# Key blocks of the products ahead: split into rounded parts and rests during the attention, and multiplied as three products

### What is the reference?

```python
x = x + concat(fox_attention, mla_attention) @ w_o
h2 = rmsnorm(x, g_ffn)
q  = (h2 @ w_pq), normalised per head
s1, s2 = q[:128] @ sub_keys[0], q[128:] @ sub_keys[1]      # per head, 128 keys each
v1, i1 = top_k(s1, 16);  v2, i2 = top_k(s2, 16)
sv, si = top_k(v1[:, None] + v2[None, :], 16)
e  = i1[si // 16] * 128 + i2[si % 16]
g  = softmax(sv)
a  = einsum('tkd,td->tk', peer_u[e], h2)
x  = x + einsum('tk,tkd->td', gelu(a) * g, peer_v[e])
y  = rmsnorm(x, g_final)
```

### What does the change do?

Five things change. (1) During the attention, the 16 key blocks of the products ahead are loaded, rounded by ScalarE, their rests made by VectorE, and both parts stored to HBM; the loads of the output weights' first part and of the rows wait for that. (2) A product ahead loads both parts and is made of three float32r products. (3) The rests of the dense rows (hl) are made by GpSimd during the choices of group X, and their rounding (hh) by ScalarE there too, instead of at the end of the later stage. (4) The norm of the last tile comes after the first gates; the transposed choices use a third bank. (5) At the start the loads and the splitting go by halves (rows and weights), four outputs each get their first half of the products first, and ScalarE does one small Copy ahead of the data.

The third tile of x2X is moved through HBM, since its place holds the rests.

```diff
+PIECE = 1024
+PIECES = AHEAD
+SPLIT_SLOTS = 3
+        def piece_at(n):
+            p = 2 * (n // 3) + n % 3
+            return p if n % 3 < 2 and p < PIECES else None
...
             yield "start", 0
+            yield from one_ahead(1)
             yield from gates(2)
...
(SyncE, start)
-            for n in range(2):
+            for n, loaded in enumerate((wr_first, wr_loaded)):
                 k = slice(n * KD // 2, (n + 1) * KD // 2)
                 ld(hT[:, k], t_in["xT"][:, k]).then_inc(x_loaded[n], 16)
-            for n, loaded in enumerate((wr_first, wr_loaded)):
-                k = slice(n * KD // 2, (n + 1) * KD // 2)
                 ld(wr[:, k], t_in["wr"][:, k]).then_inc(loaded, 16)
...
(SyncE, attention)
-            sp.wait_ge(s_done, 1)
-            load_out_weights(0, range(4))
-            load_rows(0)
+            for p in range(PIECES + 2):
+                if p >= 2:
+                    sp.wait_ge(piece_rest, p - 1)
+                    sp.wait_ge(piece_stored, 32 * (p - 2))
+                    for half, parts in zip((piece_hi, piece_lo), key_parts):
+                        ld(parts[p - 2], half[(p - 2) % SPLIT_SLOTS][:].bitcast(F32)).then_inc(piece_stored, 16)
+                if p < PIECES:
+                    ld(piece[p % SPLIT_SLOTS][:], t_in["peer_uT"][STEPS * p]).then_inc(piece_loaded[p % 2], 16)
+                if p == 5:
+                    load_out_weights(0, range(1, 4))
+            sp.wait_ge(piece_stored, 32 * PIECES)
+            load_out_weights(0, range(1))
+            load_rows(0)
...
(ScalarE: after exponentials(n) and copy_transposed(n - 2) of a unit)
+                if piece_at(n_) is not None:
+                    round_piece(piece_at(n_))      # one Copy, 128 x 1024
...
(VectorE: after row_max(n), normalise(n - 1), copy_out(n - 4) of a unit)
+                if n_ >= 1 and piece_at(n_ - 1) is not None:
+                    p = piece_at(n_ - 1)
+                    low_part(piece_lo[p % SPLIT_SLOTS][:], piece[p % SPLIT_SLOTS][:], piece_hi[p % SPLIT_SLOTS][:], piece_rounded,
+                             p + 1, piece_rest)
...
(GpSimd, last pair of group X)
+                if pair == PH // 2 - 1:
+                    pool.wait_ge(pq_done, PH)
+                    for t in range(TD):
+                        cols = slice(t * P, (t + 1) * P)
+                        pool.wait_ge(hh_ready, t + 1)
+                        nc.gpsimd.tensor_tensor(hl[:, :, cols], GR[0].h2T[:, :, cols], hh[:, :, cols].bitcast(F32),
+                                                ALU.subtract).then_inc(hl_ready, 1)
...
(SyncE, later stage)
                         load_ahead(x + 1)
+                        if x >= AHEAD - BEHIND:
+                            load_ahead_rests(x + 1)
                     sp.wait_ge(ahead_copied, x + 1)
                     ld(ahead[x], aout[:]).then_inc(ahead_stored, 16)
+                    if x < AHEAD - BEHIND:
+                        load_ahead_rests(x + 1)
...
(TensorE, multiply_ahead)
                 for k in range(KD):
-                    last = mm(ahead_bank(a), ua[a % 2][:, k], GR[0].h2T[:, k], start=(k == 0), stop=(k == KD - 1))
+                    mm(ahead_bank(a), ua[a % 2][:, k], hh[:, k], start=(k == 0), stop=False)
+                    mm(ahead_bank(a), ua[a % 2][:, k], hl[:, k], start=False, stop=False)
+                pe.wait_ge(ual_loaded[rest_slot(a)], 16 * rest_count(a))
+                for k in range(KD):
+                    last = mm(ahead_bank(a), ual[rest_slot(a)][:, k], hh[:, k], start=False, stop=(k == KD - 1))
...
(VectorE)
             norm(TD)
-            norm(TD + 1)
...
                     if x < TURNS:
                         make_gates(x)
+                    if x == 0:
+                        norm(TD + 1)
...
             dve.wait_ge(ahead_done, AHEAD)
-            for t in range(TD):
-                low_part(hl[:, :, cols], GR[0].h2T[:, :, cols], hh[:, :, cols], hh_ready, t + 1, hl_ready)
```

More of the change, by code:

```diff
@@ L236, in peer_step_kernel @@
         eidx = tile("eidx", [P, TG * SEL], U32)
+        piece = [tile(f"piece{k}", [P, PIECE], at="x2X", skip=8 * PIECE * k) for k in range(SPLIT_SLOTS)]
+        piece_lo = [tile(f"piece_lo{k}", [P, PIECE], F32R, at="x2X", skip=8 * PIECE * k) for k in range(SPLIT_SLOTS)]
+        piece_hi = [tile(f"piece_hi{k}", [P, PIECE], F32R, at="x2X", skip=8 * PIECE * k + 4 * PIECE) for k in range(SPLIT_SLOTS)]
         gT, i1T, i2T = (tile(n, [P, NTD], at="selT", skip=4 * NTD * k) for k, n in enumerate(("gT", "i1T", "i2T")))
@@ L258, in peer_step_kernel @@
         dots, gelu, wts = (tile(n, [P, PER, GROUP], at="dgw", skip=32 * (k + 1)) for k, n in enumerate(("dots", "gelu", "wts")))
-        ua = [tile(f"ua{k}", [P, KD, P], at=("ub0", "uh0")[k]) for k in range(2)]
+        ua = [tile(f"ua{k}", [P, KD, P], F32R, at=("ub0", "uh0")[k]) for k in range(2)]
+        ual = [tile("ual0", [P, KD, P], F32R, at="x2X", skip=8 * D), tile("ual1", [P, KD, P], F32R, at="wpqY1", skip=4 * D)]
+        x2_third = tile("x2_third", [P, D], at="wpqY1")
         aout, gah = tile("aout", [P, NTD]), tile("gah", [P, 2, NTD])
@@ L265, in peer_step_kernel @@
         ahead = nc.dram_tensor("first_products", [AHEAD, P, NTD], F32, kind="Internal").ap()
+        key_parts = [nc.dram_tensor(n, [AHEAD, P, D], F32, kind="Internal").ap() for n in ("keys_rounded", "keys_rests")]
+        third_rows = nc.dram_tensor("third_rows", [P, D], F32, kind="Internal").ap()
         ps = ctx.enter_context(nc.psum_tensor("ps", [P, 8, 512], F32))
@@ L304, in peer_step_kernel @@
         hh_ready, hl_ready = sem("hh_ready"), sem("hl_ready")
+        piece_loaded, piece_stored = [sem("piece_loaded0"), sem("piece_loaded1")], sem("piece_stored")
+        piece_rounded, piece_rest = sem("piece_rounded"), sem("piece_rest")
+        third_moved = sem("third_moved")
+        ual_loaded = [sem("ual_loaded0"), sem("ual_loaded1")]
         gap_ready, gap_exp, topk_done = sem("gap_ready"), sem("gap_exp"), sem("topk_done")
@@ L325, in peer_step_kernel @@
             sem(n) for n in ("dots_done", "gelu_done", "wts_ready", "half_done", "acc_done"))
-        ss3_ready, rt4_ready, y_ready, y_stored = (
-            sem(n) for n in ("ss3_ready", "rt4_ready", "y_ready", "y_stored"))
+        y_ready, y_stored = sem("y_ready"), sem("y_stored")
         act_chain, dve_chain, pool_chain = sem("act_chain"), sem("dve_chain"), sem("pool_chain")
@@ L352, in probabilities, with rest_slot, rest_count @@
             return prob[:, (2 * n + x) % 6] if n < FIRST else probS[:, x]
+        def piece_at(n):
+            p = 2 * (n // 3) + n % 3
+            return p if n % 3 < 2 and p < PIECES else None
+        def rest_slot(a):
+            return 0 if a < AHEAD - BEHIND else (a - AHEAD + BEHIND) % 2
+        def rest_count(a):
+            return sum(rest_slot(e) == rest_slot(a) for e in range(a + 1))
         def late_query_cols(h):
@@ L511, in load_out_weights @@
                     ld(GR[g].w_o[k][:], t_in["w_o"][:, 2 * k:2 * k + 2]).then_inc(wo_loaded, 16)
-            sp.wait_ge(s_done, 1)
-            sp.wait_ge(qs_ready, 3)
-            sp.wait_ge(ncs_ready, 1)
-            load_out_weights(0, range(4))
+            for p in range(PIECES + 2):
[7 more added lines that the diff above has]
+                if p == 5:
+                    sp.wait_ge(s_done, 1)
+                    sp.wait_ge(qs_ready, 3)
+                    sp.wait_ge(ncs_ready, 1)
+                    load_out_weights(0, range(1, 4))
+                    ld(gffn[:], t_in["gffn"]).then_inc(gffn_loaded, 16)
+            sp.wait_ge(piece_stored, 32 * PIECES)
+            load_out_weights(0, range(1))
             load_rows(0)
-            ld(gffn[:], t_in["gffn"]).then_inc(gffn_loaded, 16)
             sp.wait_ge(o_copied, PAIRS)
@@ L530, in _ @@
             load_out_weights(1, range(2))
+            ld(third_rows, GR[0].x2[:, 2]).then_inc(third_moved, 16)
             for h in range(2, PH):
@@ L539, in _, with load_ahead, load_ahead_rests @@
             load_values(PH - 1)
+            def load_ahead(a):
+                ld(ua[a % 2][:].bitcast(F32).rearrange("p k e -> p (k e)"), key_parts[0][a]).then_inc(ua_loaded[a % 2], 16)
+            def load_ahead_rests(a):
+                ld(ual[rest_slot(a)][:].bitcast(F32).rearrange("p k e -> p (k e)"), key_parts[1][a]).then_inc(ual_loaded[rest_slot(a)], 16)
             sp.wait_ge(pv_done, ALL)
             load_rows(1)
+            load_ahead(0)
+            sp.wait_ge(third_moved, 16)
+            load_ahead_rests(0)
             load_query_weights(1, 0)
@@ L571, in first_loads @@
                     load_gates(slice(0, 1), slice(0, 1), q)
-            def load_ahead(a):
-                ld(ua[a % 2][:].rearrange("p k e -> p (k e)"), t_in["peer_uT"][STEPS * a]).then_inc(ua_loaded[a % 2], 16)
-            load_ahead(0)
             for stage_, x in later():
@@ L580, in _ @@
                     load_query_weights(1, x + 2)
```

(78 more changed lines are left out.)

### What did one profiled run look like?

One profiled execution on the slowest core, in us unless ns is written; L12 is line 12 of the kernel. 1 busy time (PEld: TensorE's weight loads), 2 busy tenths in 40 slices (PEclk: granted clock), 3 DMA queues, 4 the chain that ended last, 5 costly groups with the idle time before them and its releaser, 6 DMA issues.

```text
span 1802.7 us, 27572 instructions
## 1 busy us (share of the span) xinstructions
PE 1714.2 (95%) x8865; PEld 1411.8 (78%) x8865; DVE 1549.6 (86%) x3230; ACT 714.6 (40%) x1189; POOL 1071.4 (59%) x776
## 2 busy tenths in 40 slices
PE   5998989999889999989999999999999999999997
PEld 5884654666477877668988898898889889888986
DVE  3318642499987988979999999999999999999999
ACT  5315640223144434334344334434443433444443
POOL 0004000035464764668887888888888888888883
PEclk9999999999889999999999999999999999999999
DMA  8122112433144546499999999999999999999997
GB/s 326 47 68 98 45 74 103 132 126 112 54 161 150 207 160 209 140 407 413 418 416 418 418 416 418 417 418 417 418 417 416 418 417 418 417 418 418 416 418 300
DMA packets 174412, 526.45 MB, mean 292 GB/s; under 512 B 18672, under 2 KB 56624, under 8 KB 170384
## 3 DMA queue, kind: packets, MB, share of 16 engines
q0 software_dynamic: 73728, 268.47, 36.7%
q1 hardware_dynamic: 75856, 232.05, 33.3%
q10 hardware_dynamic: 24768, 25.17, 4.0%
HBM read 491.63 MB, written 33.98 MB: 292 GB/s over the span
## 4 chain that ended last, share of the span: by engine, by line
DVE 33%; PE 25%; issue 16%; POOL 13%; DMA 6%; ACT 5%; POOLq 1%; DVEq 0%; ACTq 0%; SPq 0%
DVE ubuf L1865 8%; POOL ubuf L707 7%; POOL vbuf L707 6%; DMA ubuf<-in_peer_u,ix 5%; PE ps L1300 4%; DVE x2Y L1886 4%; PE ps L1404 4%; PE ps L1347 3%; DVE ul L1477 3%; DVE x2Y L1890 3%; PE ps L1269 2%; PE ps L1100 2%; PE ps L1102 2%; PE ps L1101 2%; ACT ga L1047 1%
## 5 line engine op out<-in xcount | busy, mean ns | idle before, releaser
L707 POOL DMA_INDIRECT ubuf<-in_peer_u,ix x256 | 430.9, 1683 | 111.1 <-issue 100.3
L707 POOL DMA_INDIRECT vbuf<-in_peer_v,ix x256 | 370.0, 1445 | 78.1 <-issue 78.1
L1865 DVE SCALAR_TENSOR_TENSOR ubuf<-ubuf,h2Y 128x1024 f32<-128x1024 f32 x256 | 303.4, 1223 | 3.4 <-DMA ubuf<-in_peer_u,ix 3.4
L1451 PE MATMUL ps<-hh,uh 128*128 128x384 f32 x896 | 301.1, 336 | 4.3 <-DVE hl L1477 4.3
L1452 PE MATMUL ps<-hl,uh 128*128 128x384 f32 x896 | 301.9, 337 | 0.0
L1433 PE MATMUL ps<-vh,acth 128*128 128x512 f32 x768 | 243.2, 397 | 7.5 <-DVE actl L1477 7.3
L1433 PE MATMUL ps<-vl,acth 128*128 128x512 f32 x768 | 241.0, 395 | 0.0
L1433 PE MATMUL ps<-vh,actl 128*128 128x512 f32 x768 | 240.8, 394 | 0.0
L1451 PEld LDWEIGHTS ps<-hh,uh 128*128 128x128 f32 x896 | 169.0, 189 | 9.8 <-issue 4.9
L1455 PE MATMUL ps<-hh,ul 128*128 128x384 f32 x896 | 175.1, 337 | 0.0
L1452 PEld LDWEIGHTS ps<-hl,uh 128*128 128x128 f32 x896 | 168.9, 188 | 4.8
(11 more groups left out here) (364 smaller groups left out, 2992.5 us busy)
## 6 DMA issues: line engine op xcount, KB each, us to landing
vb<-in_peer_v SPq DMA_DIRECT2D x129, 512.0 KB, 6.6
ub<-in_peer_uT SPq DMA_DIRECT2D x113, 512.0 KB, 7.0
gbuf<-gate_matrix SPq DMA_DIRECT2D x68, 384.0 KB
gate_matrix<-stage ACTq DMA_DIRECT2D x12, 2048.0 KB, 8.6
wpqX<-in_wpq SPq DMA_DIRECT2D x8, 1024.0 KB, 5.2
wpqY<-in_wpq SPq DMA_DIRECT2D x8, 1024.0 KB, 5.5
ua<-in_peer_uT SPq DMA_DIRECT2D x16, 512.0 KB, 4.4
w_oX<-in_w_o SPq DMA_DIRECT2D x4, 1024.0 KB, 7.8
```

What stands on the lines that cost most here:

```text
L707: nc.gpsimd.indirect_dma_start(out=dst[slot][:, e, :], out_offset=None, in_=t_in[table], in_offset=bass.IndirectOffsetOnAxis(ix[:, group, ...
L1451: mm(ps[:, 6 + slot, 0:NTD], uh[slot][:, k], hh[:, k], start=(k == 0), stop=False)
L1865: ins = V.scalar_tensor_tensor(out=ubuf[s][:, e], in0=ubuf[s][:, e], scalar=1.0, in1=row(h2Y), op0=ALU.mult, op1=ALU.mult, accum_out=dots[ ...
```

### What were the times without the change?

| | |
|---|---|
| time, median of 3 runs | 1805.95 us (1805.82 to 1806.9) |
| the profiled execution's own time | 1804.53 us |
| its span | 1802.7 us |
| TensorE / VectorE / ScalarE / GpSimd busy | 95% / 86% / 40% / 59% |
| TensorE in the products ahead, L1404 | 86.1 us, 256 records, 541 to 770 us |
| 32 attention units | about 170 to 258 us |
| dense and gather loop | about 772 us to the end |
| store of 2,048 KB to HBM (gate_matrix), issue to landing | 8.6 us |
| load of 512 KB (ua), issue to landing | 4.4 us |
| wait of TensorE L1451 for VectorE hl L1477 | 4.3 us, once |
| HBM traffic | 491.63 MB read, 33.98 MB written |

### What was predicted before the run?

Up to the expert loop, handovers between TensorE, ScalarE and VectorE were taken to set the time; the loop, TensorE and DMA almost full, is untouched. Terms: -4 + 12 - 11 - 5 = -8, so 1798 us, range 1781 to 1813.

### Faster or slower?

The kernel now needs 0.68% more time.

The changed kernel takes 1818.62 us (median of 4 runs, 1817.59 to 1819.66) against 1806.43 us for the kernel before on the same chip (1805.82 to 1808.29): a ratio of 1.0068, with a 95% interval of 1.0055 to 1.0081. It is slower by 12.2 us; 1798 us was forecast, with a range of 1781 to 1813. The profiled execution has a span of 1816.3 us, against 1802.7 us before.

A forecast was written before the change was run, and what follows sets the result against it.

The forecast's parts named there:

- Attention: Key blocks split during the attention: 4.5 to 5 us a block where 4 us are available, 12 us more.
- Start: Kernel start: only four halves stand ahead and the first Copy's table is fetched early, about 4 us less.
- The engines' extra work: Attention: sixteen ScalarE copies and VectorE subtractions, about 1.05 and 1.23 us each, lift VectorE to about 95%, ScalarE 89%.
- Products ahead: Stage after the attention: 0.95 us less each, 15 us for sixteen, of which 11 us are kept.
- The norm moved behind the first gates: Late in the stage before the loop: about 3 us gained; with the early rests, 5 of 7 us counted.
- The rests of the dense rows made early by GpSimd: Loop's start: spares TensorE a 4.3 us wait; with the moved norm, 5 of 7 us counted.
- The strongest way to the other side: Attention: stores pace it at 5.5 us a block, costing some 25 us; near 1811 us; slower by over 0.2%: 0.23.
- The case in which the blocks fit into the idle time: Attention: the split blocks fit into the idle time, and the kernel ends near 1787 us.

The follow-up runs named there:

- the run with the engines' work alone: Changed kernel with all sixteen roundings and subtractions, but only the first block's parts stored and used, without further loads and stores: 1798.79 us, ratio 0.9958 to the kernel before.

### Why was the prediction wrong?

A gain of 8 us was forecast, 1798 us in a range of 1781 to 1813, and the kernel became 12.2 us slower, 1818.62 us. The main cause: the split blocks go through three buffers, so that a block's load is sent only when the stores of the block three before have landed, a store round trip and a load round trip in series, and ScalarE stands in order behind the loads. The attention grew from 93.4 to 119.1 us. With five buffers in place of three, each load sent a block earlier, and the output weights loaded after the last block, the same work and the same bytes took 97.1 us there, and the kernel took 1798.53 us in place of 1818.62 us.

- **Attention, the step that failed: 12 us more forecast, 25.7 us measured.** The mechanism was named, a load waiting for stores of an earlier block; its size was not. The forecast took 4.5 to 5 us a block, from the 8.6 us of one 2 MB store, where 4 us were to be had. In the changed kernel ten blocks came 5.1 us apart (stores sent from 206.59 to 257.35 us), and with the output weights loaded after the last block all sixteen came 5.4 us apart, against 4.2 us with five buffers; this cost 15.2 us (an attention of 112.3 us against 97.1 us). The forecast also left out that 3.5 MB of output weights and g_ffn stand between two blocks in the same queue: the next load landed after 15.32 us. Loading them behind the last block took the attention from 119.1 to 112.3 us, so they cost 6.8 us. The other 3.7 us remain with five buffers: about 2.5 us in the attention's first 15 us, where TensorE's products ran partly at the lower clock (mean granted clock 0.66 from 163 to 168 us) and its waits were longer, and 1.2 us for the engines' extra work.
- **Start: right.** About 4 us less was forecast, from the splitting by halves; TensorE's first product came 4.5 us earlier, and the first scores 3.6 us. With the splitting of fifteen blocks taken out only 0.7 us of it was left at the output projection, since the attention lost 2.7 us in its first 15 us: 1.1 us of a longer wait for a ScalarE copy, and the rest in products at a mean granted clock of 0.79.
- **The engines' extra work: it did fit.** The forecast had VectorE at about 95% and ScalarE at about 89%. With all sixteen copies and subtractions but without further loads and stores, VectorE was busy for 47.39 of 55 us and ScalarE for 44.22 us, 86% and 80%. From the first score products of 128 columns, near 180 us, to the first output product the attention took 82.7 us, against 81.4 us with only one block split. Even the 24 MB fit: with five buffers the DMA share was 1.00 at 366 GB/s, and this part took 82.6 us. What counted was how early each load was sent.
- **Products ahead: right per product, not kept in full.** 0.95 us less each was forecast, and 0.99 us measured on one in the chain, 16 us for sixteen. From the first output product to the last product ahead the change took 500.2 us against 509.1 us, so 8.9 us arrived, where 11 us were forecast for this and some 3 us for moving the last tile's norm. With one block split and that norm back in front of the gates, the same stretch took 498.5 us, 10.6 us less than before: the 11 us were about right.
- **The norm moved behind the first gates: wrong in sign.** It was to give about 3 us. With one block split and the norms put back in front, on VectorE and ScalarE both, the queries of the last rows came 3.6 us earlier (513.0 against 516.6 us) and the loop's last key product 3.5 us. Against all six traces with the norm moved, counted from the first output product, the queries came 1.8 to 3.3 us earlier. The move brought the first gate product forward by only 1.0 us and puts 4.2 us of VectorE's chain between the first two gates.
- **The rests of the dense rows made early by GpSimd: the wait went, the time did not.** Together with the norm this was to give 5 us. TensorE's 4.3 us wait at the loop's start is gone, but a 3.0 us wait for a ScalarE copy stands in its place, and both kernels then go on to a load, with DMA at 414 GB/s, that lands 13.3 us later than before. The loop's last key product came 13.6 us later, which agrees with the load and not with the loop's first product (11.8 us).

The terms add up to what the traces show: 3.6 us less at the start, 25.7 us more in the attention and 8.9 us less behind it make 13.2 us, and the profiled run was 13.6 us longer.

The strongest way to the other side had been named, stores that pace the attention at 5.5 us a block, cost 25 us and end near 1811 us. The pace came near (5.4 us without the weights between the blocks), but alone it cost 15.2 us, not 25: the size of the attention's loss fits only because the weights' 6.8 us and the 3.7 us above come on top, and that is luck. The case in which the blocks fit into the idle time was put near 1787 us; by the forecast's own terms it is 1786 us, and the run with five buffers took 1798.53 us, since the terms behind the attention gave less than forecast and the attention kept 3.7 us.

The Trainium skill, in "DMA: Bandwidth & Descriptors", section "Rules for kernel authors", says to issue a DMA early, compute meanwhile and wait on its semaphore late, so that its fixed cost is hidden. The runs agree: with five buffers, sent one block earlier, a load that took 6.9 us held nothing up, and with three buffers one of 5.3 us did.

### What carries over to other kernels?

Where work is put into the idle time of engines that run in order, count the round trips of its buffers against the time between two uses, not only the engines' busy time and the bytes: here 1.5 MB a block fitted, and the three buffers did not; for the loads alone, without the stores, three were enough (1797.68 us). Look also at what else shares the queue between two of the loads; a burst of 3.5 MB there was worth 6.8 us. A gain in the middle counts only up to the next thing waited for: ask which transfer or engine that is before adding it to the sum.

### What did the hardware show that was not expected?

DMA's share of 0.90 in the changed kernel looked like the limit but was not: with the weights loaded after the last block the stretch from 175 to 230 us had a share of 0.83 and 291 GB/s with three buffers, and 1.00 and 366 GB/s with five, for the same work in all. And stalls of TensorE cost twice, once as a wait and once in the products behind it. In the changed kernel sixteen products of the attention took 1.97 us at 211.56 us, in a stretch (207 to 216 us) with a mean granted clock of 0.62, where the same sixteen take 1.09 us in the kernel before. Over the stretch from 175 to 230 us of the changed kernel the mean granted clock was 0.82, a mean of its two levels of 1.2 and 2.4 GHz, while in the run with the engines' work alone, where TensorE waited less, it was 1.00. The Trainium skill's page "TensorE: Matmul & The Clock Gate", in its section "What's actually happening", says that an idle engine goes to 1.2 GHz and a busy one to 2.4 GHz. The trace agrees with that: TensorE was busy for 42.50 of 55 us at 0.82, and for 49.25 us at 1.00.
